# A hybrid decoder block on eight cores: attention rests during each norm, lends its score banks, and squares are summed by pairs

## The diff under test

While a norm runs, from its first rstd on, attention starts no new scores. The pass waits until the score banks 3 to 5 are closed and then takes them: with attention alive four groups follow the chunks and a fifth bank holds the sum of squares; with attention gone it is five groups and the sum, as banks 6 and 7 are free then. In the pass ScalarE squares two chunks with one instruction of 1024 columns, VectorE adds the two halves, and TensorE sums over partitions and over the eight pairs in PSUM with one ones-matmul each. All other running sums of squares move from GpSimd to VectorE.

```diff
-            if main.need[0] == "join":
+            if main.need[0] == "cond":
+                if main.need[1]():
+                    mr = 0.0
+            elif main.need[0] == "join":
...
-                c = [b for b in (0, 1, 2) if b not in bank_open][:2]
-                more = [b for b in (3, 4, 5) if b not in bank_open]
-                c = c + (more[1:] if S.alive("att") else more)
-                c = c[:n]
+                c = [2, 1] + ([3, 4, 5] if S.alive("att") else [3, 4, 5, 6, 7])
+                c = [b for b in c if b not in bank_open][:n + 1]
                 bank_open.update(c)
-                return [ps[b] for b in c]
+                return [ps[b] for b in c[:-1]], ps[c[-1]]
...
             def square_acc(ac, first, src, sreads):
...
-                    act(t[:], src, AF.Square, sreads, [(t, None)])
-                    pool(lambda: nc.gpsimd.tensor_tensor(out=ac[:], in0=ac[:], in1=t[:], op=ALU.add), [(ac, None), (t, None)], [(ac, None)])
+                    act(t, src, AF.Square, sreads, [(sqt, k)])
+                    dve(lambda: nc.vector.tensor_tensor(out=ac[:], in0=ac[:], in1=t, op=ALU.add), [(ac, None), (sqt, k)], [(ac, None)])
...
-                        yield ("cond", lambda: any(b not in bank_open for b in (3, 4, 5)))
+                        yield ("cond", lambda: not norm_state["on"] and any(b not in bank_open for b in (3, 4, 5)))
...
-                held = grab(5)
+                yield ("cond", lambda: not any(b in bank_open for b in (3, 4, 5)))
+                held, sb_ = grab(5)
...
+                def pair_add():
+                    dve(lambda: nc.vector.tensor_tensor(out=acc[0][:], in0=sqt[:, 0:512], in1=sqt[:, 512:1024], op=ALU.add), [(sqt, None)], [(acc[0], None)])
+
+                def pair_mm(p):
+                    P.add("pe", lambda: nc.tensor.matmul(sb_[:], onesf[:], acc[0][:], start=(p == 0), stop=(p == 7)), reads=[(acc[0], None), (onesf, None)], writes=[(sb_, None)], cost=4 * MM)
...
-                    square_acc(acc[0], c == 0, t[:], [(t, None)])
+                    if c % 2 == 0 and c:
+                        pair_add()
+                    if c % 2:
+                        act(sqt[:], pairs[c // 2][:], AF.Square, [(pairs[c // 2], None)], [(sqt, None)], cost=1.04)
...
+                    if c % 2 == 0 and c:
+                        pair_mm(c // 2 - 1)
+                norm_state["on"] = False
+                pair_add()
+                yield ([(acc[0], None), (onesf, None)], [(sb_, None)])
+                pair_mm(7)
+                act(r[:], sb_[:], AF.Ln, [(sb_, None)], [(r, None)], scale=1.0 / 2048, bias=EPS)
+                release(sb_)
+                act(r[:], r[:], AF.Exp, [(r, None)], [(r, None)], scale=-0.5)
...
+                norm_state["on"] = True
                 yield from rstd_g(acc[0], rb[0])
```

More of the change, by code:

```diff
@@ L328, in build @@
         acc = [sb("acc%d" % i, [128, 512], F32) for i in range(2)]
-        sqt = [sb("sqt%d" % i, [128, 512], F32) for i in range(2)]
+        sqt = sb("sqt", [128, 1024], F32)
         Tst = sb("Tst", [128, 4, 256], F32)
@@ L375, in build @@
         mT = [carve("B", "mT%d" % c, 2 * c, [128, 512], F32) for c in range(16)]
+        mP = [carve("B", "mP%d" % c, 4 * c, [128, 1024], F32) for c in range(8)]
+        fP = [[carve("S%d" % s, "fP%d_%d" % (s, c), 4 * c, [128, 1024], F32) for c in range(8)] for s in range(2)]
         NA = 24
@@ L512, in run @@
             acc_state = {"n": 0}
+            norm_state = {"on": False}
             def square_acc(ac, first, src, sreads):
@@ L517, in square_acc @@
                 else:
-                    t = sqt[acc_state["n"] % 2]
+                    k = acc_state["n"] % 2
                     acc_state["n"] += 1
-                    act(t[:], src, AF.Square, sreads, [(t, None)])
-                    pool(lambda: nc.gpsimd.tensor_tensor(out=ac[:], in0=ac[:], in1=t[:], op=ALU.add), [(ac, None), (t, None)], [(ac, None)])
+                    t = sqt[:, k * 512:(k + 1) * 512]
+                    act(t, src, AF.Square, sreads, [(sqt, k)])
+                    dve(lambda: nc.vector.tensor_tensor(out=ac[:], in0=ac[:], in1=t, op=ALU.add), [(ac, None), (sqt, k)], [(ac, None)])
             def rstd_g(ac, r):
@@ L895, in spawn_att, with norm_pass @@
                     S.spawn("att%d_%d" % (J, l), att_g(J, l), att_units(J), window)
-            def norm_pass(tiles, addend, g_in, g_out, weights, banks, pans, each):
-                held = grab(5)
+            def norm_pass(tiles, pairs, addend, g_in, g_out, r, weights, banks, pans, each):
+                yield ("cond", lambda: not any(b in bank_open for b in (3, 4, 5)))
+                held, sb_ = grab(5)
                 for n, bk in enumerate(held):
@@ L915, in norm_pass @@
                     writes = [(bk, None) for bk in held]
+                    pans_t = {k: v[1] for k, v in pans.items()}
                     yield (reads, writes)
@@ L923, in f @@
                         return last
-                    pans_t = {k: v[1] for k, v in pans.items()}
                     P.add("pe", f, reads=reads, writes=writes, cost=len(held) * MM)
+                    if c % 2 == 0 and c:
[7 more added lines that the diff above has]
+                act(r[:], r[:], AF.Exp, [(r, None)], [(r, None)], scale=-0.5)
             def dense_g(J, aux):
@@ L968, in dense_g @@
                 pre_up, pans = {}, {}
-                yield from norm_pass(mT, lambda c: (fT[s][c][:], fT[s][c]), G_POST, G_MPRE, w_fm["up"], pre_up, pans, store_h1)
+                yield from norm_pass(mT, mP, lambda c: (fT[s][c][:], fT[s][c]), G_POST, G_MPRE, rb[1], w_fm["up"], pre_up, pans, store_h1)
                 ac = {"n": 0}
-                first_up = True
                 for q in range(4):
@@ L984, in dense_g @@
                                 yield from fm(pn, i * 128, K16, lambda k: u2[:, k, :], lambda k: [(u2, k)], bk)
-                            if first_up:
-                                first_up = False
-                                yield from rstd_g(acc[0], rb[1])
                             dve(lambda r_=r_, bk=bk: nc.vector.scalar_tensor_tensor(out=r_[:], in0=bk[:], scalar=0.0, in1=rb[1][:], op0=ALU.max, op1=ALU.mult),
@@ L1028, in dense_g @@
                 pre_pg, pans = {}, {}
-                yield from norm_pass(F, lambda c: hx[c], G_MPOST, G_PLE, w_fm["pg"], pre_pg, pans, load_pp)
-                first_pg = True
+                yield from norm_pass(F, fP[s], lambda c: hx[c], G_MPOST, G_PLE, rb[1], w_fm["pg"], pre_pg, pans, load_pp)
                 for fp in range(8):
@@ L1039, in dense_g @@
                             yield from fm(pn, i * 128, K16, lambda k: u2[:, k, :], lambda k: [(u2, k)], bk)
[L1040 to L1043, removed]
+                        dve(lambda tt=tt, bk=bk: nc.vector.tensor_tensor(out=tt[:], in0=bk[:], in1=rb[1][:], op=ALU.mult), [(bk, None), (rb[1], None)], [(tt, None)])
                         release(bk)
```

## The computation

```python
def rmsnorm(h, gain):
    hf = h.astype(jnp.float32)
    hf = hf * lax.rsqrt(jnp.mean(hf * hf, axis=-1, keepdims=True) + EPS)
    return (hf * gain.astype(jnp.float32)).astype(h.dtype)
...
        u = rmsnorm(h, norm_mix_pre[i])
        m = mixer_block(u, ...)      # gated linear attention + stick-breaking attention, merged
        h = h + rmsnorm(m, norm_mix_post[i])
        u = rmsnorm(h, norm_mlp_pre[i])
        f = jnp.square(jax.nn.relu(u @ w_mlp_up[i])) @ w_mlp_down[i]
        h = h + rmsnorm(f, norm_mlp_post[i])
        e = p[i] @ w_ple_proj[i]
        g = jax.nn.sigmoid(rmsnorm(h, norm_ple[i]) @ w_ple_gate[i])
        h = h + g * e
```

## Baseline

| | us |
|---|---|
| median of 3 runs | 5412.28 (5410.87 to 5416.92) |
| the profiled execution: time, span | 5421.96, 5420.9 |
| PE busy | 4817.7 (89%) |
| DVE busy | 1481.8 (27%) |
| ACT busy | 2050.3 (38%) |
| POOL busy | 953.6 (18%) |

### Its profile

The page is one execution under the profiler, slowest core; times in us unless marked ns, Lnnn a source line. Parts: engine busy times, 40 slices in busy tenths (PEclk is TensorE's granted clock), DMA queues, the critical chain, the costliest instruction groups (busy, mean ns, idle before and its releaser), DMA issues.

```text
span 5420.9 us, 68239 instructions; the slowest of 8 cores (5391.3 to 5420.9 us)
## 1 busy us (share of the span) xinstructions
PE 4817.7 (89%) x22192; PEld 2145.9 (40%) x22192; DVE 1481.8 (27%) x2546; ACT 2050.3 (38%) x3801; POOL 953.6 (18%) x1104
## 2 busy tenths in 40 slices
PE   3797898979996888998999688989799997989997
PEld 1343344434442334443444233444244442434442
DVE  1132232231224223223122431322322224241114
ACT  2124423452334221554444531256544555331014
POOL 3111001222013200122200330012200023130014
PEclk9998999999998989999999989999899998999998
DMA  6887687878784878686778478868477785889894
GB/s 150 176 152 166 143 144 144 167 144 159 147 166 102 171 159 150 127 171 131 158 138 162 99 167 160 149 130 162 107 140 140 136 165 101 149 171 159 153 172 104
DMA packets 223671, 798.62 MB, mean 147 GB/s; under 512 B 54464, under 2 KB 112192, under 8 KB 146528
## 3 DMA queue, kind: packets, MB, share of 16 engines
q0 software_dynamic: 83520, 601.04, 63.5%
q1 hardware_dynamic: 139808, 193.23, 11.6%
HBM read 1344.85 MB, written 50.33 MB: 257 GB/s over the span
## 4 chain that ended last, share of the span: by engine, by line
PE 70%; DMA 13%; DVE 7%; ACT 6%; issue 3%; POOL 1%; SPq 0%; ACTq 0%; DVEq 0%; POOLq 0%
PE ps L476 60%; DMA xst<-xs 9%; DMA areaW<-kcache 3%; PE ps L868 2%; ACT areaB L458 2%; PE ps L870 2%; PE ps L847 2%; ACT areaW L458 2%; PE ps L882 2%; DMA vcache<-areaC 1%; DVE areaS L908 1%; ACT sqt L458 1%; DVE areaW L876 1%; DVE areaB L908 1%; DVE areaS L910 1%
## 5 line engine op out<-in xcount | busy, mean ns | idle before, releaser
L476 PE MATMUL ps<-areaC,ring 128*128 128x512 bf16 x5728 | 1327.8, 385 | 54.0 <-DVE areaB L1049 51.8
L476 PE MATMUL ps<-areaS,ring 128*128 128x512 bf16 x5120 | 1156.9, 380 | 8.6 <-DVE areaW L645 8.6
L476 PE MATMUL ps<-areaB,ring 128*128 128x512 bf16 x4864 | 1111.1, 382 | 59.1 <-DVE areaC L595 51.0
L458 ACT ACTIVATE areaW<-ps 128x512 bf16<-128x512 f32 (+7 forms) x1328 | 667.9, 525 | 503.7 <-PE ps L870 186.0
L476 PEld LDWEIGHTS ps<-areaC,ring 128*128 128x128 bf16 x5728 | 562.0, 99 | 736.7 <-issue 116.6
L458 ACT ACTIVATE areaB<-areaB 128x512 f32<-128x512 f32 (+1 forms) x704 | 444.0, 631 | 983.0 <-DVE areaB L988 679.5
L476 PEld LDWEIGHTS ps<-areaS,ring 128*128 128x128 bf16 x5120 | 499.7, 98 | 597.7 <-issue 18.3
L476 PEld LDWEIGHTS ps<-areaB,ring 128*128 128x128 bf16 x4864 | 477.7, 99 | 635.1 <-issue 80.4
L521 POOL TENSOR_TENSOR acc<-acc,sqt 128x512 f32<-128x512 f32 x360 | 468.1, 1300 | 905.9 <-ACT sqt L458 886.8
L458 ACT ACTIVATE areaW<-areaW 128x512 bf16<-128x512 f32 (+4 forms) x656 | 373.3, 569 | 99.7 <-DVE areaW L876 24.8
L876 DVE TENSOR_TENSOR areaW<-areaW 128x512 bf16<-128x512 bf16 (+3 forms) x608 | 261.5, 442 | 502.5 <-PE ps L870 435.2
(11 more groups left out here) (118 smaller groups left out, 2915.7 us busy)
## 6 DMA issues: line engine op xcount, KB each, us to landing
ring<-w_up POOLq DMA_DIRECT2D x128, 1024.0 KB, 9.4
ring<-w_dn POOLq DMA_DIRECT2D x128, 1024.0 KB, 9.5
xst<-xs SPq DMA_DIRECT2D x128, 512.0 KB, 7.2
ring<-w_gv POOLq DMA_DIRECT2D x32, 1024.0 KB, 10.9
ring<-w_sk POOLq DMA_DIRECT2D x32, 1024.0 KB, 11.6
ring<-w_sv POOLq DMA_DIRECT2D x32, 1024.0 KB, 10.5
ring<-w_ga POOLq DMA_DIRECT2D x32, 1024.0 KB, 9.3
ring<-w_gb POOLq DMA_DIRECT2D x32, 1024.0 KB, 9.0
```

Of the source, the lines that this page charges most:

```text
L458: P.add("act", lambda: nc.scalar.activation(out=out, in_=in_, func=func, **kw), reads=reads, writes=writes, cost=cost)
L476: last = nc.tensor.matmul(o, l, r, start=(start and i == 0), stop=(stop and i == len(items) - 1))
```

## Measured

The edit saved 1.4% of the run time.

The changed kernel takes 0.9856 of the time before (95% interval 0.9811 to 0.9901): 5414.26 us becomes about 5336. The two executions behind this took 5322.47 and 5350.20 us. On another chip the ratio was 0.9837 (0.9768 to 0.9906).

The account below looks back on a forecast made before the run. TensorE was taken to set the time nearly everywhere except the eight norm passes. Six passes net 60 us and the last two 10, so 5412 - 70 gives about 5343 us; predicted 5345 us, range 5300 to 5402.

Parts of the forecast that it names:

- the pace of the new pass: In the six norm passes with attention resting: eight pairs of chunks at about 4.1 us, 33 us; a pass takes 37 us.
- The saving: In the six norm passes with attention alive: 21 us of wall time a pass, 125 us in six.
- The last two passes: Norm passes without attention, about 40 us each: they lose the GpSimd additions and shrink about 5 us each, 10 together.
- what comes back: In dense stretches: 65 attention matmuls a pass at 0.22 us each, so about 15 us a pass comes back.
- the lent banks: In the six passes: a fourth group follows, 64 matmuls in place of 48, taking 4 us out of the dense part.
- The feared way to a slower kernel: fp32 ones-matmuls and lower clock stretch passes to 47 us, attention pays more in dense parts; near 5435 us; slower 0.09.
- The running sums that moved to VectorE outside the passes: Running sums elsewhere than the passes: they find VectorE about 27% busy and were counted as nothing.

## Review

### Why the prediction was right

The forecast was 5345 us, 70 us less than before; measured were 0.9856 and 0.9837, about 78 to 88 us less. The direction, the mechanism and the range held. The terms were less exact than the sum. As means over the cores the passes gave 135 + 10 us where 125 + 10 were forecast, the dense stretches took back 30 us where 66 were forecast, and the projection stretches grew by 14 us that weren't forecast. That makes 101 us, of which the slowest core of that execution shows 72. So that the sum came out near is in part luck: a payback put 36 us too high met two losses that weren't counted, the 14 us and the uneven cores.

**The main cause.** Attention's instructions no longer stand among those of the norm in the in-order queues of ScalarE and VectorE. In the six norm passes with attention alive the time from the first scaling on VectorE to the last matmul that follows a chunk fell from 339 to 204 us (means over the cores). With the rest alone (attention waits, squares still summed one by one on GpSimd) they fell to 232 us and the kernel took 0.9904 of its time, 56 us less as a mean over cores. With the new squares alone (pair squares, all sums off GpSimd, attention running through) the passes kept 310 us and the kernel took 0.9933, 38 us less. The two make 94 us, and the whole change made 94 on one chip and 101 on another, so within the noise they add up. In the passes too: 107 and 30 us make 137, and the whole change took off 135.

**Right: the pace of the new pass.** It was put at 4.1 us a pair of chunks from single durations in the trace before, and measured at 4.09. A pass was put at 37 us with the chains around it. It measured 34 us from the first scaling on, and the chain before that (sum over partitions, then logarithm and exponential on ScalarE) 3.2 us, from 2961.58 to 2964.81 us on core 7. The saving was put at 21 us a pass and measured at 22.5. The last two passes were to lose 5 us each by leaving GpSimd, and did: 78.5 to 68.5 us together. With attention's rest alone they stayed at 77.1, with the new squares alone they took 68.3, so it is the squares. What held them before shows in the kernel with the rest alone: VectorE's scaling takes 0.75 us by itself and 1.75 us when it starts beside a GpSimd addition. Taking GpSimd out and squaring by pairs weren't tried apart. The Trainium skill, "SBUF — State Buffer", section "Who interferes with whom", says that a VectorE instruction with two SBUF inputs contends with a GpSimd instruction that reads SBUF; this trace agrees, and both engines are seen to be delayed (GpSimd's addition 1.26 to 1.76 us).

**Right in kind, sized too high: what comes back.** Attention's work had to be done elsewhere, most of it in the dense stretches, where TensorE is busy for up to 99%. The forecast was 15 us a pass for it, less 4 for the lent banks (attention's score banks, in which a fourth group of matmuls can follow the chunks), 66 us in all. The dense stretches grew by 30 us. About 330 attention matmuls stood in the six passes, not 390: the forecast took the 65 of one window for all, while five passes had 54 to 61 and one had 32. At 0.22 us they are 73 us. The lent banks took in 128 matmuls more, not 96, since two of the passes had had two groups and not three; at 0.22 us that is 28 us. The difference is 45 us. The trace also shows where the matmuls went: 163 more are recorded in the dense stretches and 38 more in the projection stretches (core 7). The 163 are 36 us at 0.22 us each, near the measured 30.

The price isn't the same in every kernel, though. With the rest alone 142 more matmuls stood in the dense stretches and these grew by 52 us; with the new squares alone it was 51 more, and they shrank by 9. So the new squares make the dense stretches shorter as well, by about 20 us beside the rest alone (2417 against 2438 us). The running sums outside the passes, moved from GpSimd to VectorE, seem to be some 12 us of that; what the rest is wasn't tested.

**Sized too high: the lent banks.** The forecast took every following matmul off the dense stretches at 0.22 us. With two groups instead of four, 192 matmuls less in the passes, the kernel lost 16 us as a mean over cores (12 to 23 by which are averaged), not 42. With three groups the mean over cores didn't move by more than its noise, while the dense stretches grew by 11 us for 60 matmuls, 0.18 us each. So lending was a small part of the gain, some 10 to 20 us, and attention's rest is what paid most. Why the kernel loses less than the matmuls' duration stays open.

**Not forecast.** The slowest core gained less than the mean, 78 us against 100 on the first chip and 88 against 94 on the second. In the profiled execution the cores are 95 us apart where they were 30 before; there the mean granted clock of single cores lies between 0.956 and 0.967, and the two cores at 0.956 are the late ones. It isn't so in every execution: in the other one of the same chip they are 28 us apart. What spreads them wasn't found. The feared way to a slower kernel, passes stretched to 47 us by ones-matmuls and clock, didn't occur: the ones-matmuls fit into the 34 us beside VectorE's chain, and the granted clock in these passes rose from 0.80 to 0.90. The running sums that moved to VectorE outside the passes were counted as nothing. Put back on GpSimd they made the dense stretches 12 us longer, while the mean over cores moved by 3 us, which can't be told from nothing.

### What to carry to other kernels

Background work that fills idle time isn't free when it shares in-order queues with a chain that sets the pace. Compare what it gets done in the stretch, at its price in the busy stretches, with what it adds to the stretch: here some 73 us of work (an estimate: 330 matmuls at 0.22 us) had cost 107 us of passes. Cost the remaining chain from single durations in the timeline, per period of the loop, with the small waits. And don't put an addition on GpSimd beside a VectorE chain with two SBUF inputs only because GpSimd is idle: here it more than doubled VectorE's instructions that started beside it.

### What the runs showed of the hardware

The traces compared here show two levels of TensorE's clock, full and half; a figure between them is a mean over a stretch. In the six passes it was 0.80 of full before and 0.90 after, though the passes have fewer matmuls in them (583 recorded a core before, 468 after): they are packed into 204 us in place of 339. In the kernel with the rest alone, with 390 matmuls in 232 us, it was 0.72, and in the one with three groups, with 378 in 201 us, 0.90. With the new squares alone, attention running through and 590 matmuls in 310 us, it was 0.88. The third pass on core 7, before, then with the rest alone, the squares alone and three groups:

```profile
core 7: us, PE busy (x), PEclk, DMA share, GB/s
2445.03:2502.53 57.50, 35.90 (x109) 0.84 0.34 108
```

```profile
2427.80:2465.51 37.71, 23.48 (x65) 0.70 0.44 136
```

```profile
2424.50:2479.59 55.09, 34.13 (x105) 0.91 0.36 110
```

```profile
2454.70:2488.50 33.80, 19.89 (x63) 0.91 0.43 144
```

The last two differ from the first two in the eight ones-matmuls in float32 of each pass, 1.02 us for the two records of one, and three groups differ from the rest alone little in the number of matmuls. So the ones-matmuls are the likelier reason for the higher clock than attention or the number of matmuls; the pace of the pass differs too, and no run has them alone. The clock didn't set the length of these passes: with two groups it was 0.78 (an execution that also has stretches at 0.81 of full) and a pass took 33.5 us, with three groups it was 0.90 and a pass also took 33.5.
